# The modulation's rows made with a two-column operand, turned into feature columns, and applied after X's transposes

### What is the reference?

```python
def first_block(x, c, w_ada, b_ada, g_norm, w_in, ...):
    mod = c @ w_ada[l] + b_ada[l]                 # c is [1, 1024], w_ada [1024, 3072]
    shift, scl, gate = jnp.split(mod, 3, axis=-1)
    h = rms_norm(x, g_norm[l]) * (1.0 + scl[:, None, :]) + shift[:, None, :]
    proj = h @ w_in[l]                            # [256, 1024] @ [1024, 5120]
    ...                                           # pooling, attention, two up products, their gated sum
    x = x + gate[:, None, :] * (merged @ w_out[l])
    return rms_norm(x, g_final)
```

### Which lines change?

The weights of the modulation are cut into chunks of 256 rows and 1024 columns, four chunks for each of scale, shift and gate. C_PARTS is now two columns per feature tile, the high and the low part of c, so that one matmul with the weights' high part and one with their low part give two partial rows; a product with two ones adds the two rows and lays the sum out as feature columns (128 partitions, 8 columns). Bias and norm gain come in as rows of `vec` and are added in that layout. X is only scaled by its root mean square before its transposes; SCALE and SHIFT are applied when the transposes are split. The gate's four chunks are placed behind P1 in the stream, and their products between TY1 and TA1; two matmuls with three rows of ones and the bias as third row make GATE as 128 equal rows. X is loaded as two halves; the broadcasts of `b_ada` and `g_norm` are gone.

```diff
@@ -197,11 +201,13 @@
                                   "od_router_2", "fox_w_in_3", "fox_w_out_3", "nsa_w_in_3", "nsa_w_ck1_3",
                                   "nsa_w_ck2_3", "nsa_w_cv1_3", "nsa_w_cv2_3", "nsa_w_out_3")}
 
-        ada_order = [2, 3, 0, 1, 4, 5]
-        c_ada = [cols(w["w_ada"], 512 * i, 512) for i in ada_order]
-
+        def ada_chunks(i):
+            return [(chunk(kcols(w["w_ada"], D * i, D, a, 2), 2, D), a, 2) for a in range(0, KD, 2)]
+
+        c_scale, c_shift = ada_chunks(1), ada_chunks(0)
         in1_order = [1024, 1536, 2048, 0, 512, 2560, 3072, 3584, 4096, 4608]
         c_in1 = [cols(w["w_in"], c, 512) for c in in1_order]
+        c_gate1 = ada_chunks(2)
         c_pup, c_aup = rows_of(w["w_pool_up"], 0, 4), rows_of(w["w_attn_up"], 0, 4)
         c_out1 = rows_of(w["w_out"], 0, KD)
@@ -629,9 +635,9 @@
         band_in, rel_in, c_hi0, c_lo0 = sem("band_in"), sem("rel_in"), sem("c_hi0"), sem("c_lo0")
 
 
-        ada_ps, ada_used = sem("ada_ps"), sem("ada_used")
-        h1 = sem("h1")
-        T1 = Transposes(normed(None), split=True)
+        ada_rows, ada_cols, ada_set, xn_set = sem("ada_rows"), sem("ada_cols"), sem("ada_set"), sem("xn_set")
+        gate_rows, gate_ps, gate_set = sem("gate_rows"), sem("gate_ps"), sem("gate_set")
+        T1 = Transposes([(lambda tt, k=k: XN[:, tt, k * 128:k * 128 + 128], xt_dest(k), None) for k in range(KD)], split=True)
@@ -642,8 +648,16 @@
         BAND = O_FLAT[:, 0:1536].rearrange("p (g n) -> p g n", g=4)
         GRP = O_FLAT[:, 1536:2048].rearrange("p (g n) -> p g n", g=4)
 
-        C_COLUMNS = vec[:, VEC_ROWS["c"][0]:VEC_ROWS["c"][0] + 8].unsqueeze(2).to_broadcast([128, 8, 128])
-        C_PARTS = [x[:, :, :].rearrange("p k s -> p (k s)").rearrange("p (k m) -> p k m", k=KD) for x in (HTH, HTL)]
+
+        C = vec[:, VEC_ROWS["c"][0]:VEC_ROWS["c"][0] + 8]
+        C_PARTS = HTL[:, 0, 0:16].rearrange("p (k m) -> p k m", m=2)
+        ADA_ROWS = [P[0:2, i, 0:D] for i in range(2)]
+        GATE_ROWS = QT[:, 4:8, :].rearrange("p k s -> p (k s)")
+        SCALE, SHIFT = stat[:, 8:16], stat[:, 16:24]
+        XT1 = P[:, :, 3072:4096].rearrange("p t (k s) -> p t k s", s=S)
+
+        def vec_rows(name, i=0, n=8):
+            return vec[:, VEC_ROWS[name][0] + i:VEC_ROWS[name][0] + i + n]
         TY1 = Transposes([(lambda tt, g=g: P[:, tt, g * 128:g * 128 + 128], xt_dest(g), col("pool_scale", g))
                                  for g in range(4)], split=True)
@@ -658,11 +672,8 @@
         OUT1 = OutProduct(c_out1, xt)
         gfin_in, gfin2_in = sem("gfin_in"), sem("gfin2_in")
 
-        SHIFT = O[:, 0, :]
         GAIN = KT[:, 4:8, :].rearrange("p k s -> p (k s)")
         GATE = QT[:, 4:8, :].rearrange("p k s -> p (k s)")
-        B_ADA = P[:, 0, 0:3072]
-        G_NORM = P[:, 1, 0:1024]
         XN = P[:, :, 3072:4096]
         LAMS = QT[:, 4, :]
 
@@ -1356,10 +1367,13 @@
         @block.scalar
         def _(act):
 
-            act.dma_start(O[0:NVEC, 1, 0:128], t["vec"]).then_inc(vec_in, 16)
-            act.dma_start(B_ADA, t["b_ada"].rearrange("a n -> (a n)").partition_broadcast(128)).then_inc(ada_in, 16)
-            act.dma_start(G_NORM, t["g_norm"].rearrange("a n -> (a n)").partition_broadcast(128)).then_inc(ada_in, 16)
-            act.dma_start(X[:, :, :], t["x"].rearrange("b (t p) n -> p (b t) n", p=128)).then_inc(small_in, 16)
+            act.dma_start(O[0:NVEC_IN, 1, 0:128], t["vec"]).then_inc(vec_in, 16)
+            act.dma_start(O[NVEC_IN:NVEC_IN + 24, 1, 0:128],
+                          t["b_ada"].rearrange("a (r p) -> (a r) p", p=128)).then_inc(vec_in, 16)
+            act.dma_start(O[NVEC_IN + 24:NVEC, 1, 0:128], t["g_norm"].rearrange("a (r p) -> (a r) p", p=128)).then_inc(vec_in, 16)
+            for tt in range(TT):
+                act.dma_start(X[:, tt, :], t["x"].rearrange("b (t p) n -> p (b t) n", p=128)[:, tt, :]).then_inc(ada_in, 16)
+            act.dma_start(GATE_ROWS[2:3, :], t["b_ada"][:, 2 * D:3 * D]).then_inc(small_in, 16)
             act.dma_start(small[:, :], t["small"][0:NSM].partition_broadcast(128)).then_inc(small_in, 16)
             act.dma_start(co[:, :], t["co"]).then_inc(small_in, 16)
@@ -1367,19 +1381,33 @@
 
 
             act.wait_ge(vec_set, 1)
-            nc.scalar.activation(C_PARTS[0], C_COLUMNS, ACT.Copy).then_inc(c_hi0, 1)
-            split_until(act, c_ada[1][-1][0] + SPLIT)
+            nc.scalar.activation(C_PARTS[:, :, 0], C, ACT.Copy).then_inc(c_hi0, 1)
+            split_until(act, c_scale[1][0])
             rms_act(act, XN)
-            split_until(act, c_ada[5][-1][0] + SPLIT)
-            T1.act(act)
-            T1.wait(act)
+            for i, chunks in enumerate((c_scale, c_shift)):
+                split_until(act, chunks[-1][0] + SPLIT)
+                used(act, chunks[-1][0])
+                nc.scalar.activation(ADA_ROWS[i][:, 0:512], bank[2 * i][0:2, :], ACT.Copy).then_inc(ada_rows, 1)
+            act.wait_ge(ada_set, 2)
+            for i in range(T1.n):
+                act.wait_ge(turn_ready, T1.b + i + 1)
+                for k in range(2 * i, 2 * i + 2):
+                    last = nc.scalar.activation(XTH[:, k, :], bank[4 + i][:, k % 2 * S:k % 2 * S + S], ACT.Identity,
+                                                bias=SHIFT[:, k:k + 1], scale=SCALE[:, k:k + 1])
+                last.then_inc(turn_act, 1)
             act.dma_start(BAND, t["band"]).then_inc(band_in, 16)
             act.dma_start(GRP, t["w_pool_grp"][0].rearrange("g c d -> c g d")).then_inc(band_in, 16)
             P1.act(act, {3: lambda: TQ1.act(act)})
             A1.act(act)
             TY1.act(act)
+            split_until(act, c_gate1[-1][0] + SPLIT)
+            used(act, c_gate1[-1][0])
+            act.wait_ge(small_in, 64)
+            nc.scalar.activation(GATE_ROWS[0:2, 0:512], bank[6][0:2, :], ACT.Copy).then_inc(gate_rows, 1)
             TA1.act(act)
-            act.wait_ge(h1, 1)
+            act.wait_ge(gate_ps, 1)
+            for half_ in range(2):
+                nc.scalar.activation(GATE[:, 512 * half_:512 * half_ + 512], bank[6 + half_][:, :], ACT.Copy).then_inc(gate_set, 1)
             act.dma_start(GAIN, t["g_final"].partition_broadcast(128)).then_inc(gfin_in, 16)
             with nc.allow_non_contiguous_dma(reason="eight columns"):
@@ -1568,43 +1596,39 @@
             link(dve, nc.vector.tensor_copy(vec[:, :], bank[7][:, 0:NVEC]))
             dve.sem_inc(vec_set, 1)
             dve.wait_ge(c_hi0, 1)
-            nc.vector.tensor_tensor(C_PARTS[1], C_COLUMNS, C_PARTS[0].bitcast(F32), ALU.subtract).then_inc(c_lo0, 1)
-
-            def modulation(m):
-                split_until(dve, c_ada[m][-1][0] + SPLIT)
-                if m == 0:
-                    dve.wait_ge(ada_in, 16 * 2)
-                used(dve, c_ada[m][-1][0])
-                kind, half = ada_order[m] // 2, slice(512 * (ada_order[m] % 2), 512 * (ada_order[m] % 2) + 512)
-                dest = (SHIFT, GAIN, GATE)[kind][:, half]
-                nc.vector.tensor_tensor(dest, bank[m % 4][:, :], B_ADA[:, 512 * ada_order[m]:512 * ada_order[m] + 512],
-                                        ALU.add).then_inc(ada_used, 1)
-                if kind == 1:
-                    dve.wait_ge(ada_used, m + 1)
-                    link(dve, nc.vector.scalar_tensor_tensor(out=dest, in0=dest, scalar=1.0, in1=G_NORM[:, half],
-                                                             op0=ALU.add, op1=ALU.mult))
-
-
-            modulation(0)
-            modulation(1)
-            dve.wait_ge(small_in, 16 * 4)
+            nc.vector.tensor_tensor(C_PARTS[:, :, 1], C, C_PARTS[:, :, 0].bitcast(F32), ALU.subtract).then_inc(c_lo0, 1)
+            split_until(dve, c_scale[1][0])
+            dve.wait_ge(ada_in, 16 * TT)
             dve.sem_inc(x_ready, TT)
             rms(dve)
             scaled(dve)
             for tt in range(TT):
-                last = nc.vector.scalar_tensor_tensor(out=XN[:, tt, :], in0=X[:, tt, :], scalar=stat[:, tt:tt + 1],
-                                                      in1=GAIN, op0=ALU.mult, op1=ALU.mult)
-            link(dve, last)
-            modulation(2)
-            modulation(3)
-            dve.wait_ge(ada_used, 4)
-            split_until(dve, c_ada[4][-1][0] + SPLIT)
-
-            link(dve, nc.vector.tensor_tensor(O[:, 1, :], XN[:, 1, :], SHIFT, ALU.add))
-            nc.vector.tensor_tensor(O[:, 0, :], XN[:, 0, :], SHIFT, ALU.add).then_inc(h1, 1)
-            modulation(4)
-            modulation(5)
-            T1.dve(dve)
+                nc.vector.tensor_scalar(XN[:, tt, :], X[:, tt, :], stat[:, tt:tt + 1], None, ALU.mult).then_inc(xn_set, 1)
+
+            def ada_row(i, chunks):
+                split_until(dve, chunks[-1][0] + SPLIT)
+                used(dve, chunks[-1][0])
+                nc.vector.tensor_copy(ADA_ROWS[i][:, 512:1024], bank[2 * i + 1][0:2, :]).then_inc(ada_rows, 1)
+
+            ada_row(0, c_scale)
+            split_until(dve, c_shift[2][0])
```

(63 more changed lines are left out.)

### Where does the old version spend its time?

One profiled execution on the slowest core, in us unless ns is written; L12 is line 12 of the kernel. 1 busy time (PEld: TensorE's weight loads), 2 busy tenths in 40 slices (PEclk: granted clock), 3 DMA queues, 4 the chain that ended last, 5 costly groups with the idle time before them and its releaser, 6 DMA issues.

```text
span 2201.4 us, 26408 instructions
## 1 busy us (share of the span) xinstructions
PE 2034.7 (92%) x9748; PEld 1688.6 (77%) x9748; DVE 1554.5 (71%) x1719; ACT 1308.7 (59%) x1390; POOL 111.8 (5%) x101
## 2 busy tenths in 40 slices
PE   6998797799999989999999999999999999999687
PEld 4787686678887878787888878787877877787576
DVE  5644673555457678888988888888889854664565
ACT  5444267443444467777777777777776755444243
POOL 0000210000000031000000000000007001000000
PEclk9999899899999999999999999999999999999698
DMA  9753542445555159999999999999999957154100
GB/s 354 237 179 106 172 157 75 153 159 187 192 171 191 59 215 394 360 391 356 381 369 369 387 364 376 371 383 355 379 369 378 353 172 229 51 165 136 39 1 29
DMA packets 236505, 537.23 MB, mean 244 GB/s; under 512 B 12453, under 2 KB 23697, under 8 KB 236305
## 3 DMA queue, kind: packets, MB, share of 16 engines
q1 hardware_dynamic: 225536, 515.80, 65.4%
q10 hardware_dynamic: 9072, 14.14, 1.8%
q0 software_dynamic: 1824, 6.31, 0.8%
HBM read 523.10 MB, written 13.12 MB: 244 GB/s over the span
## 4 chain that ended last, share of the span: by engine, by line
PE 80%; DVE 9%; ACT 6%; issue 4%; DMA 2%; ACTq 0%; DVEq 0%; SPq 0%; POOLq 0%; POOL 0%
PE bank L394 23%; PE bank L396 23%; PE bank L395 23%; DVE WL L944 3%; PE bank L508 2%; ACT WH L940 2%; PE bank L520 1%; PE bank L300 1%; DMA ring<-in_w_ada 1%; PE bank L2291 1%; PE bank L534 1%; PE bank L532 1%; PE bank L530 1%; PE bank L361 1%; ACT XTH L1104 1%
## 5 line engine op out<-in xcount | busy, mean ns | idle before, releaser
L944 DVE TENSOR_TENSOR WL<-ring,WH 128x2048 fp32r<-128x2048 f32 (+1 forms) x487 | 1116.1, 2303 | 367.3 <-ACT WH L940 364.5
L940 ACT ACTIVATE WH<-ring 128x2048 fp32r<-128x2048 f32 (+1 forms) x487 | 928.1, 1910 | 429.0 <-PE bank L396 403.6
L394 PE MATMUL bank<-WH,XTH 128*128 128x512 f32 (+2 forms) x1936 | 761.5, 393 | 30.9 <-DVE XTL L321 7.9
L396 PE MATMUL bank<-WH,XTL 128*128 128x512 f32 (+2 forms) x1936 | 751.0, 388 | 0.0
L395 PE MATMUL bank<-WL,XTH 128*128 128x512 f32 (+2 forms) x1936 | 750.9, 388 | 0.0
L394 PEld LDWEIGHTS bank<-WH,XTH 128*128 128x128 f32 x1936 | 370.8, 192 | 111.7 <-issue 19.2
L396 PEld LDWEIGHTS bank<-WH,XTL 128*128 128x128 f32 x1936 | 369.8, 191 | 74.6
L395 PEld LDWEIGHTS bank<-WL,XTH 128*128 128x128 f32 x1936 | 370.9, 192 | 70.3
L394 PE MATMUL bank<-WH,HTH 128*128 128x512 f32 x588 | 234.3, 398 | 28.2 <-DVE WL L944 19.2
L396 PE MATMUL bank<-WH,HTL 128*128 128x512 f32 x588 | 230.8, 393 | 0.0
L395 PE MATMUL bank<-WL,HTH 128*128 128x512 f32 x588 | 230.7, 392 | 0.0
(11 more groups left out here) (392 smaller groups left out, 1473.5 us busy)
## 6 DMA issues: line engine op xcount, KB each, us to landing
ring<-in_od_we_gate SPq DMA_DIRECT2D x112, 1024.0 KB, 7.0
ring<-in_od_we_up SPq DMA_DIRECT2D x112, 1024.0 KB, 7.3
ring<-in_od_we_down SPq DMA_DIRECT2D x112, 1024.0 KB, 6.9
ring<-in_w_in SPq DMA_DIRECT2D x20, 1024.0 KB, 5.1
ring<-in_fox_w_in SPq DMA_DIRECT2D x16, 1024.0 KB, 5.3
ring<-in_nsa_w_in SPq DMA_DIRECT2D x14, 1024.0 KB, 5.0
ring<-in_w_ada SPq DMA_DIRECT2D x12, 1024.0 KB, 14.1
ring<-in_ev_w_in SPq DMA_DIRECT2D x12, 1024.0 KB, 5.3
```

Source lines behind the costliest of these rows:

```text
L394: nc.tensor.matmul(out, x[0], wt[0][:, k, :], start=start, stop=False, skip_group_check=check)
L396: return nc.tensor.matmul(out, x[1], wt[0][:, k, :], start=False, stop=stop, skip_group_check=check)
L940: nc.scalar.activation(wh, slot_ap(n, nk, width), ACT.Copy).then_inc(hi_made, 1)
L944: nc.vector.tensor_tensor(wl, slot_ap(n, nk, width), wh.bitcast(F32), ALU.subtract).then_inc(lo_made, 1)
```

### How fast was the old version?

| what | us |
|---|---|
| median of 3 runs | 2201.31 |
| profiled execution | 2203.12 |
| its span | 2201.4 |
| TensorE busy in the span | 2034.7 (92%) |
| VectorE busy | 1554.5 (71%) |
| ScalarE busy | 1308.7 (59%) |

### What happened to the run time?

New time over old: 0.9984, so close to no change.

The changed kernel takes 2198.79 us (median of 20 runs, 2195.15 to 2205.55) against 2202.34 us before (20 runs beside them). The ratio is 0.9984, with a 95% interval of 0.9977 to 0.9991: a small gain, 3.5 us of medians, where 12 had been forecast. The profiled execution's span went from 2201.4 to 2198.3 us.

The account below looks back on a forecast made before the run. Waits for weights and splits before the first projection, and for transposes and copies behind the attention, were taken to decide, TensorE being full between: 2201.3 - 22.5 + 10.7 = 2189.5 us, range 2182 to 2196.5.

Parts of the forecast that it names:

- the start: From kernel start to first projection: eight chunks instead of twelve precede it, so it starts near 44 us, gaining 22 to 23.
- The hand-overs: Before the first projection: scale's row, columns and gain end at 30.6 us; later row, columns and shift take about 2.
- Behind the attention: Between attention and up product: gate splits, row copy and outer products move its start from 208.25 to near 219, losing 10.7.
- weights on time: At the start: without the bias and norm broadcasts, the eighth weight chunk arrives at 28.5 us, when the sixth did before.
- the sixth split: At the start, on the way to the scale: the sixth weight chunk's split was put at 28 us.
- TensorE's products of the modulation: At the start: they shrink from 144 matmuls to 96, 64 of them staying there, and are off the path.
- the transposes' two parts: Just before the first projection: the first transposes' two parts take about 2 us.
- The four splits between the hand-overs: Between scale and shift at the start: four more splits, from 30.6 us, end at 39.8.
- the later stages: After the up product's start: the stages keep their order and cost.
- The other side: Start hand-overs cost 10 us more, gate chunks serialise at half clock for 20, giving about 2209 us; slower 0.04.

### Why was the prediction wrong?

The forecast was 2189.5 us, 11.8 less, with 2182 to 2196.5 as range; 2198.79 was measured. The direction was right, the gain came out as less than a third, and the largest miss is in one term, the start: 22.5 us forecast, 14.5 measured.

**The main cause of the small gain.** The change lets the first projection start 14.5 us earlier (52.31 us against 66.78) and gives most of it back: 1.1 us in the projection, 9.0 up to the first up product and 1.6 up to the sum of the two gated branches, which leaves 2.7 us there and 3.1 at the end. Three things keep it small. At the start the second chunk's split stands behind the norm, which waits for X: with that split alone moved ahead of the norm the projection started at 45.19 us, and the kernel took 2195.3 us. The hand-overs of scale and shift (VectorE and ScalarE copy the row out of PSUM, eight matmuls turn it into columns, VectorE adds bias and gain) lie on the path as well: without them the projection started at 43.99 us, and the kernel took 2188.46 us. Behind the attention the gate's four chunks are a cost of their own: with the gate's product left out the up product started at 193.58 us instead of 203.88, and the kernel took 2188.63 us.

**The start, forecast near 44 us, measured 52.31: the step that failed.** The forecast said that with weights on time (the eighth chunk at 28.5 us) the sixth split would be done at 28, that the norm moves ahead of most splits, and that TensorE's products of the modulation are off the path. The sixth split was done at 32.26, 4.3 us late. The norm is a wait for X, which lands at 12.8 us, while the second chunk is there at 10.9, and the forecast has no term for that wait. Nor were the products off the path: TensorE takes the second chunk, X's transposes and the third chunk in this order, there are three split buffers, and the fifth and the sixth split waited for products that would free one (2.4 and 1.7 us of idle time on ScalarE). So the delay of the second split reached the sixth. With the second split moved ahead of the norm those two waited for weights instead, the sixth was done at 27.57 us, where the forecast had put it, and the projection started 7.1 us earlier. With the third split moved as well it started 4.5 us later again (49.68), because that chunk comes later than X and then the norm waits; the kernel's time did not tell these two apart (2195.16 and 2195.3 us).

**The hand-overs, two terms that were mis-sized.** Row copy, columns and gain of the scale were forecast as 2.6 us and measured 3.3; row copy, columns and shift as 2 us and measured 4.4; the transposes' two parts as 2 us and measured 3.0 (49.31 to 52.31). Together that is 4.1 us more than counted, and in the shift's columns alone the lower clock took 1.6 of it: with the second split moved ahead, the shift's columns took 1.96 us instead of 3.58. The four splits between the hand-overs were right: 9.2 forecast, 9.3 measured. With the row copies and columns left out, and scale and shift taken from the bias alone, the projection started at 43.99 us, so none of the hand-over is hidden. Eight matmuls of one column each look like nothing and take 1.9 us at full clock and 3.58 at the lower one. The 4.3 us of the sixth split, these 4.1 and 0.1 of the splits between are the 8.5 us by which the projection missed the forecast's steps, which add up to 43.8 us.

**The clock, a term that was left out.** TensorE waits between its short pieces of work at the start, and the granted clock of the changed kernel is 0.83, 0.73 and 0.59 in the three stretches of 10 us from 30 us on, where before it was 1.00, 0.66 and 1.00. The second chunk's products took 3.53 us instead of the 1.87 of the third chunk's (for them only the durations show the lower level, the granted clock reads 1.00 there), and the first dozen matmuls of the projection 0.43 instead of 0.23 us each. With the waits filled by matmuls of constants the attention began 5.2 us earlier and the kernel took 2195.63 us. The 2.4 us of this that fall ahead of the projection are a part of the terms above and do not come on top of them; the other 2.9 lie in the projection. The levels are the 1.2 and 2.4 GHz that the Trainium skill names in "TensorE: Matmul & The Clock Gate", under "What's actually happening"; it says there that the throttled state is the default and activity lifts it, and the trace agrees: after the 5 us wait behind the first chunk the products run at 0.43 us each, after filler at 0.23. The kernel before, with 144 matmuls of the modulation ahead of the projection instead of 64, ran partly at the lower clock as well (its granted clock was 0.50 from 20.5 to 23.2 us and 0.51 from 43.2 to 47.4), so how much of the 5.2 us the smaller amount of work itself brought is not shown.

**Behind the attention, forecast as a loss of 10.7 us.** From the last projection copy to the up product it was 9.0 us more than before (33.5 against 24.5), and 10.6 to the sum of the branches. The mechanism was as forecast, the size 1.7 us too large at the up product: four splits of 2.2 us in a row on VectorE, the copy, and 1.98 us of outer products. That the later stages keep their cost was right within 2 us: from the up product to the sum of the branches 1.6 us were lost (32.1 us against 30.5, at a granted clock of 0.84 against 0.89), and from there to the end 0.4 gained.

**What the parts are worth.** The changed kernel with the gate's chunks put back ahead of the projection took 2206.37 us, ratio 1.001 to the kernel before, and the projection started at 68.08 us, later than before's 66.78, although TensorE has a third fewer matmuls for the modulation. The products had been on the path (10.4 us of them in a row in the kernel before), so fewer of them can save time there, but this arrangement also adds the hand-overs, the wait for X, and the low parts of X's transposes, which VectorE makes ahead of the gate's splits. No run separates the two, and what the two-column form is worth without these additions stays open. The gain of the change came with moving the gate's four chunks: 15.8 us at the start against 9.0 us behind.

**The other side.** The strongest way to a slower kernel named hand-overs that cost 10 us more than counted, and the gate's chunks serialised with their splits at half clock. The hand-overs came, at 4.1 us. The half clock came at the start and not with the gate: behind the attention the granted clock was 0.95 up to the up product. The second split's wait for X stands in neither side.

**What stays open.** With the second split moved ahead of the norm the lead over the changed kernel was 8.9 us in the profiled execution and 5.7 us by the ratios of all runs; executions of one kernel spread over 4 to 11 us. The stages behind the sum of the branches, which no run changed, took 1958.2 us in one trace (that without the hand-overs) and 1965.2 in another (that without the gate's product), so a trace's lead at the start need not be there at the end; what makes them differ was not looked into. Each milestone here comes from one execution.

### What carries over to other kernels?

Ahead of every wait in an engine's program, ask what that engine could still do before it: a split of 2.3 us fitted into the wait for X and let the projection start 7 us earlier, through three split buffers and a higher clock, and the next one, whose data came later than X, put that start back by 4.5 us. Work that moves from one place to another costs at its new place what the engine in front of it has to do there, so price it at both ends: here 15.8 us against 9.0. Making matmuls fewer need not pay, even where a split waits for them, if it takes a relay between engines to use their result: a relay of row copy, eight tiny matmuls and a vector add cost 3.3 and 4.4 us on the path here.

### What did the runs show of the hardware?

- Eight matmuls in plain float32 of two rows and one column took 1.87 to 1.96 us at full clock (granted clock 1.00) and 3.58 us at the lower one (0.50), about what eight products of a weight chunk's parts take, of 512 columns each (1.87 and 3.53 us). Plain float32 matmuls of 128 columns cost the same (14 in 3.32 us, 0.24 us each), and of 512 columns four times as much (two in 1.98 us): from 1 to 128 columns the number of columns did not set the price.
- Matmuls whose results nobody reads kept TensorE's clock up through waits of 3 to 5 us: the work behind them ran at 0.23 us a matmul instead of 0.43, and the kernel was shorter with them in it (2195.63 against 2198.79 us; by the ratios 0.9965 against 0.9984).
- With the second split ahead of the norm, 7.1 us at the start became 11.4 us at the sum of the branches (224.57 against 235.98 us). Of the 4.3 us added, 2.9 fell between the up product's start and that sum, where the same work took 29.2 us (from 195.34) instead of 32.1 and the granted clock was 0.94 instead of 0.84.
- ScalarE's change of table between the squares and the root of the norm took 1.28 us (15.11 to 16.39 us) and the root began 0.02 us behind it. The Trainium skill, "ScalarE: Activation LUTs", "What ACT_TABLE_LOAD costs", gives about 1283 ns for the load, which agrees. It gives about 1380 ns of draining on top, and here the measurement differs: the last instruction of the squares ended at 15.10 us and the load began at 15.11.
